# A recurrent unit's input projection: half of its columns by a seven-product scheme

**Trace summary.** The page is one execution under the profiler, slowest core; times in us unless marked ns, Lnnn a source line. Parts: engine busy times, 40 slices in busy tenths (PEclk is TensorE's granted clock), DMA queues, the critical chain, the costliest instruction groups (busy, mean ns, idle before and its releaser), DMA issues.

```text
span 2882.7 us, 41911 instructions
## 1 busy us (share of the span) xinstructions
PE 2837.2 (98%) x17485; PEld 2422.1 (84%) x17485; DVE 1873.5 (65%) x2657; ACT 755.2 (26%) x1409; POOL 349.6 (12%) x382
## 2 busy tenths in 40 slices
PE   9999999999999999999999999999999999999999
PEld 8888888888678888888788888888888867888888
DVE  5577765466677774554766588888545435888753
ACT  1513410023532430012456621111010373211201
POOL 0312000120003000010033210111110021111101
PEclk9999999999999999999999999999999999999999
DMA  4222232322012313121200132222222100222320
GB/s 147 71 88 88 74 102 67 95 76 86 30 48 71 117 59 117 59 91 45 64 3 4 32 103 88 88 88 81 81 88 88 59 1 30 88 88 88 110 80 31
DMA packets 190055, 209.87 MB, mean 73 GB/s; under 512 B 9524, under 2 KB 182668, under 8 KB 189868
## 3 DMA queue, kind: packets, MB, share of 16 engines
q1 hardware_dynamic: 189676, 207.11, 22.3%
q10 hardware_dynamic: 192, 0.08, 0.0%
HBM read 205.04 MB, written 2.10 MB: 72 GB/s over the span
## 4 chain that ended last, share of the span: by engine, by line
PE 91%; DVE 5%; ACT 2%; issue 1%; POOL 0%; DVEq 0%; ACTq 0%; POOLq 0%
PE pp L277 57%; PE pp L497 9%; PE pp L151 7%; PE pp L275 3%; PE pp L3685 2%; PE pp L2891 1%; DVE arena L360 1%; PE pp L1947 1%; PE pp L2874 1%; PE pp L3662 1%; PE pp L2402 1%; PE pp L3719 1%; PE pp L2845 1%; PE pp L1971 1%; PE pp L1958 1%
## 5 line engine op out<-in xcount | busy, mean ns | idle before, releaser
L277 PE MATMUL pp<-arena 128*128 128x256 f32 (+2 forms) x7952 | 1741.6, 381 | 8.4 <-DVE arena L1579 2.2
L277 PEld LDWEIGHTS pp<-arena 128*128 128x128 f32 x7952 | 1506.4, 190 | 241.3 <-issue 5.8
L497 PE MATMUL pp<-arena 128*128 128x256 f32 x1248 | 269.7, 379 | 0.0
L497 PEld LDWEIGHTS pp<-arena 128*128 128x128 f32 x1248 | 236.7, 190 | 32.8
L372 ACT COPY arena<-pp 128x512 f32<-128x512 f32 (+2 forms) x54 | 31.4, 582 | 678.9 <-PE pp L277 575.2
L151 PE MATMUL pp<-arena 128*128 128x256 f32 (+2 forms) x928 | 204.7, 382 | 1.5 <-DVE arena L1302 1.5
L151 PEld LDWEIGHTS pp<-arena 128*128 128x128 f32 (+1 forms) x928 | 172.6, 186 | 32.3 <-DMA arena<-in_lru_w_in_dram 1.6
L1324 POOL TENSOR_TENSOR sq<-sq 128x512 f32<-128x512 f32 (+2 forms) x41 | 70.4, 1717 | 827.7 <-ACT sq L1315 824.6
L3441 ACT ACTIVATE arena<-arena,par 128x528 f32<-128x528 f32 (+1 forms) x88 | 67.5, 814 | 380.4 <-DVE arena L3473 380.4
L360 DVE TENSOR_TENSOR arena<-arena 128x256 f32<-128x256 f32 (+8 forms) x148 | 153.5, 1056 | 5.6 <-POOL arena L3517 2.4
L3517 POOL TENSOR_TENSOR arena<-arena 128x528 f32<-128x528 f32 (+1 forms) x44 | 70.8, 1608 | 489.0 <-DVE arena L3485 489.0
(11 more groups left out here) (430 smaller groups left out, 3146.2 us busy)
## 6 DMA issues: line engine op xcount, KB each, us to landing
arena<-in_ffn_up_dram SPq DMA_DIRECT2D x44, 1024.0 KB, 5.1
arena<-in_mlp_w_dram SPq DMA_DIRECT2D x40, 1024.0 KB, 6.1
arena<-in_mlp_w_dram SPq DMA_DIRECT2D x48, 512.0 KB, 4.5
arena<-in_ffn_down_dram SPq DMA_DIRECT2D x16, 1408.0 KB, 7.4
arena<-in_fox_w_in_dram SPq DMA_DIRECT2D x12, 1024.0 KB, 5.3
arena<-in_lru_w_in_dram SPq DMA_DIRECT2D x8, 1024.0 KB, 6.6
arena<-in_lru_w_out_dram SPq DMA_DIRECT2D x4, 1024.0 KB, 5.0
arena<-in_fox_w_out_dram SPq DMA_DIRECT2D x4, 1024.0 KB, 5.3
```

Source lines behind the costliest of these rows:

```text
L277: return pe.matmul(k.pp[seventh(k, name, n, i) % NB][:, j, 0:hw], stationary[i][:, kk, j * P:(j + 1) * P], moving[i][:, kk, :], start=kk = ...
L497: mm = pe.matmul(bank[:, j * GW:(j + 1) * GW], w[:, kk, j * P:(j + 1) * P], x[:, kk, :], start=first and j == 0 and kk == 0, stop=kk == 1, ...
```

**Starting point.**

- time, median of 3 runs: 2885.43 us (2882.29 to 2888.17)
- the profiled execution: own time, span: 2884.47 us, 2882.7 us
- TensorE busy: 2837.2 us (98%)
- VectorE busy: 1873.5 us (65%)
- ScalarE busy: 755.2 us (26%)
- GpSimd busy: 349.6 us (12%)
- mean granted TensorE clock: 0.998
- chain that ended last, by engine: PE 91%, DVE 5%, ACT 2%, issue 1%

**Reference program.**

```python
u = h @ w_in                                   # 512 x 1024 @ 1024 x 2048
gate_branch, x_branch = jnp.split(u, 2, axis=-1)
xc = causal_depthwise_conv(x_branch, conv_w, conv_b)
r = jax.nn.sigmoid(einsum(xc, w_r) + b_r)      # 16 blocks of 64
i = jax.nn.sigmoid(einsum(xc, w_i) + b_i)
...
_, hs = lax.associative_scan(combine, (a, bt), axis=1)
y = gelu(gate_branch) * hs
return y @ w_out
```

**Patch.** The x branch's first four tiles stay as they were. The last four are made by seven products of 8 matmuls (`lru_x1`). GpSimd makes the four weight sums, in the memory of `lgate`; VectorE makes the four input sums, in the memory of `lT`, ahead of the first tile's eviction; ScalarE keeps the first product; VectorE combines the products, multiplies by `rs`, and convolves tiles 4 and 5 ahead of the last quarter and 6 and 7 behind it. The diff:

```diff
@@ -1464,7 +1464,8 @@
     t0, hw = META, SEQ // 2
     w_in, w_out = k.A["lru_w_in"][0], k.A["lru_w_out"][0]
     hb = k.h_base
-    plan_product(k, "lru_x", w_in, [(D, 2 * D)], "dve")
+    plan_product(k, "lru_x", w_in, [(D, D + 2 * GW)], "dve")
+    plan_seven(k, "lru_x1", w_in, [(D + 3 * GW, D + 2 * GW)])
     k.psum.add("params_rest", ["act"])
     k.psum.add("lru_ri", ["act"] * (2 * KT))
     plan_product(k, "lru_gate", w_in, [(0, D)], "dve")
@@ -1473,7 +1474,16 @@
     T_ = [k.ring[:, 0:KH, KT + i, 0:hw] for i in range(3)]
     S_ = [k.work(i * KH * GW, KH, GW) for i in range(3)]
     to, uo = (k.work(3 * KH * GW + i * 2 * hw, 2, hw) for i in range(2))
+    xsum_s, xin_s = weight_steps(k, 1), input_steps(k, 4)
     osum_s, oin_s = weight_steps(k, 2), input_steps(k, 4 * KH)
+    X = k.h[:, :, 1 + t0:1 + TOK]
+
+    def quarter_of(buffer, i):
+        return buffer[:, 2 * i:2 * i + 2, :].rearrange("p a b -> p (a b)").rearrange("p (t n) -> p t n", t=KH)
+
+    Tx = [quarter_of(k.lT, i) for i in range(4)]
+    Sx = [quarter_of(k.lgate, i) for i in range(3)]
+    tx, ux = (halves(k.lgate[:, 6 + i, :]) for i in range(2))
     c16 = k.small[:, 32:40]
     gr, gg = (k.psum.base[n] for n in ("lru_ri", "lru_gate"))
     xb, xc, r, i, T, gate = k.xb, k.xc, k.lr, k.li, k.lT, k.lgate
@@ -1487,6 +1497,12 @@
 
     def pe(e):
         product(e, k, "lru_x", h_tile(k, t0), h_wait(e, k, hb))
+
+        def ready_x(i, kk):
+            if i in NEEDS:
+                xin_s.wait(e, NEEDS[i])
+
+        product_seven(e, k, "lru_x1", X, Sx, Tx, hw, ready_x, xsum_s)
         turn_other_rows(e, k)
         e.wait_ge(k.wri_loaded, 64)
         for f in range(KT):
@@ -1516,6 +1532,7 @@
         e.activation(le, la, ACT.Exp, scale=-1.0).then_inc(lam_s, 1)
         e.wait_ge(lam_s, 2)
         e.activation(la, le, ACT.Ln, bias=1.0).then_inc(lam_s, 1)
+        keep_first(e, k, "lru_x1", 0, tx, hw)
         g = k.psum.base["params_rest"]
         filled(e, k, g)
         freed(k, g, e.copy(k.par[:, P:5 * P], k.pp[g % NB][:, 0, :]))
@@ -1552,12 +1569,11 @@
         e.tensor_scalar(c8, le, 8.0, None, ALU.mult).then_inc(lam_s, 1)
         e.tensor_scalar(nc8, le, -8.0, None, ALU.mult).then_inc(lam_s, 1)
         e.tensor_scalar(c16, le, 16.0, None, ALU.mult).then_inc(lam_s, 1)
+        e.wait_ge(k.h_ready, hb + KT)
+        input_sums(e, X, Tx, 0, KH, hw, xin_s, 0)
         e.wait_ge(made, 1)
-        for f in range(KT):
-            g = tile(k, "lru_x", f)
-            filled(e, k, g)
-            freed(k, g, e.tensor_tensor(halves(xb[:, f, 3:3 + SEQ]), k.pp[g % NB][:, :, 0:hw], halves(k.rs[:, 0:SEQ]), ALU.mult))
-            was_read(e, k, g)
+
+        def convolved(f):
             link(e, k, e.tensor_scalar(xc[:, f, :], xb[:, f, 0:SEQ], pcol(k, "conv_w0", f), pcol(k, "conv_b", f),
                                        ALU.mult, ALU.add))
             for j in range(1, 4):
@@ -1566,6 +1582,32 @@
                 if j < 3:
                     link(e, k, op)
             op.then_inc(conv, 1)
+
+        def x_add(e, quarter, w, y, op, g):
+            f, c = pair_tile(quarter, 1), 3 + quarter[1] * hw
+            out = xb[:, f:f + 2, c:c + hw]
+            ins = e.tensor_tensor(out, w, y, op)
+            if g is None:
+                link(e, k, ins)
+            else:
+                freed(k, g, ins)
+                was_read(e, k, g)
+            link(e, k, e.tensor_tensor(out, out, by_token(k, quarter, hw), ALU.mult))
+
+        for f in range(4):
+            g = tile(k, "lru_x", f)
+            filled(e, k, g)
+            freed(k, g, e.tensor_tensor(halves(xb[:, f, 3:3 + SEQ]), k.pp[g % NB][:, :, 0:hw], halves(k.rs[:, 0:SEQ]), ALU.mult))
+            was_read(e, k, g)
+            convolved(f)
+
+        def two_convolved(e):
+            for f in (4, 5):
+                convolved(f)
+
+        combine(e, k, "lru_x1", 0, tx, ux, hw, x_add, late=two_convolved)
+        for f in (6, 7):
+            convolved(f)
 
         def scan(f):
             e.wait_ge(m2_s, f + 1)
@@ -1605,6 +1647,8 @@
 
     def pool(e):
         e.memset(xb[:, :, 0:3], 0.0).then_inc(made, 1)
+        weight_sums(e, k, "lru_x1", 0, Sx, xsum_s, 0)
+        weight_sums(e, k, "lru_x1", 0, Sx, xsum_s, 1)
         for f in range(KT):
             was_read(e, k, gr + 2 * f + 1)
             e.wait_ge(conv, f + 1)
```

**Predicted.** TensorE was taken to set the time, with VectorE following tile by tile. Saving 3.5 us, waits of 3.6 and 2.8 us: about +3 us, 2888.5 us, between 2884 and 2895; chances: faster 0.04, same 0.72, slower 0.24.

**After the run.** Run time stayed within half a per cent, up by 0.24%.

The changed kernel takes 2892.87 us (median of 12 runs, 2888.94 to 2895.83) against 2886.68 us (12 runs, 2882.28 to 2889.12) for the kernel before on the same chip: ratio 1.0024, 95% interval 1.0017 to 1.0031, so about 6.2 us slower (4.9 to 8.9 us by the interval). The profiled execution took 2893.22 us, with a span of 2889.9 us and a mean granted clock of 0.997.

The account below looks back on a forecast made before the run.

Parts of the forecast that it names:

- The saving: Second half of the projection: 64 matmuls become 56, at 0.434 us each, so 3.5 us of TensorE go.
- The front wait: Before tile 3: input sums (4.9 us) delay tile 0's eviction past 1.3 us of slack; TensorE waits 3.6 us for its bank.
- The back wait: After the turned rows and one gate pair: TensorE waits 2.8 us for the last product's bank, read only after two convolutions.
- two convolutions of 2.9 us: VectorE after the sixth product: part of 8.5 us, with three operations of about 0.7 us and the eviction itself.
- The sum -3.5 + 3.6 + 2.8: Matmuls saved, wait before tile 3 and wait at the gates: about +3 us in all, giving 2888.5 us.
- The strongest way to be slower: GpSimd's weight sums still running slow VectorE's input sums from 4.9 to 11.7 us, time 2895 us; chance of slower overall 0.24.
- Nothing later gives the delay back: After the gates: the gate product runs straight after, so the delay of about 3 us stays to the end.

**Why the prediction was right in direction and short in size.**

**The main cause.** The change is slower by 6.2 us because it makes TensorE wait twice for VectorE, and because TensorE's clock falls to its lower level with each wait. In the trace the first wait costs 3.55 us and the low clock behind it 1.79 us; the second wait costs 4.10 us and the low clock behind it 2.8 us (the last seven of the eight pairs of gate matmuls in 14.95 us in place of 12.2); the eight matmuls saved give 3.51 us back. That is 8.7 of the 8.96 us by which the gate branch's product begins later, and some 2 us of these are regained far behind. With the input sums moved behind the convolution of tile 1, one convolution in place of two ahead of the last quarter, and GpSimd's products of the input gate held until the last convolution, only one wait of 0.32 us was left, and the same seven products made the kernel faster than before: 2882.19 against 2886.09 us, ratio 0.9988 (0.9979 to 0.9997).

**The saving: right.** It was put at 3.5 us from 0.434 us a matmul; the seven products took 24.17 us where four tiles took 27.68 us.

**The front wait: right.** Four input sums were costed at 4.9 us and took 4.87 us; TensorE was to wait 3.6 us for the bank of tile 0, the first of the four plain tiles, which tile 3 needs, and tile 3 began 3.55 us late. With the input sums moved behind the convolution of tile 1, and nothing else changed, the kernel took 2886.27 us, a ratio of 1.0005 (0.9995 to 1.0014) to before in place of 1.0024.

**The back wait: right in mechanism, undersized.** The last product's bank is read only after two convolutions; the wait for it was to be 2.8 us and was 4.10 us. The mis-sized term is the "two convolutions of 2.9 us": the second took 0.54 + 3.29 us, since the first gate pair had by then released GpSimd's product of the input gate, and one step of 0.75 us beside it took 1.72 us. That is about 1 of the 1.3 us; the rest is a gap of 0.14 us ahead of the next matmul, and roundings. The Trainium skill, "GPSIMD Engine Reference", section "Key points", says that GpSimd shares its SBUF interfaces with VectorE and contends with VectorE instructions that have two SBUF inputs; the trace agrees, 1715 ns at most against a median of 752 ns for that step.

**The step that was missing: the clock.** The sum -3.5 + 3.6 + 2.8 counted TensorE's work at full speed on both sides of each wait. The granted clock fell to 0.50 after TensorE had stood 3.4 us without work, and again with the wait of 4.1 us, and that made 1.8 + 2.8 = 4.6 us, more than the forecast of the whole change. It was tested by itself: with useless matmuls in both waits, and VectorE as late as ever, the clock stayed at 1.00 and the gate branch's product began 4.5 us sooner, counted from tile 2. This is read from the trace; the times alone do not settle it, with a ratio to before of 1.0019 (1.0010 to 1.0029) against 1.0024 (1.0017 to 1.0031). The Trainium skill, "TensorE: Matmul & The Clock Gate", section "HAM oscillation — how this bites in real kernels", tells of a kernel in which every wait for a DMA throttles TensorE, so that the next tile's work starts at the lower clock; the trace agrees for waits on VectorE, with 0.50 behind both, though at the front the first 0.6 us of tile 3 still ran at 1.00.

**The strongest way to be slower: it did not occur.** GpSimd's weight sums were to slow the input sums if they still ran; they ended by 31.8 us, 1.3 us before the input sums began.

**"Nothing later gives the delay back": nearly.** The product began 8.96 us late and the profiled span is 7.2 us longer; two places far behind the change regained about 1 us each. The cause of this stays open: each is seen in single traces only.

**Sum and range.** The stretch from tile 2 to the gate branch's product was forecast 3 us longer and was 8.96 us longer in the trace; 4.6 us of the difference is the clock and 1.3 us the back wait. The measured 2892.87 us lies in the range of 2884 to 2895 us, but that is luck: the upper end had been drawn for the slowed input sums, which did not occur, and the clock, which took their place, stood in no term.

**What to carry to other kernels.**

Where one engine is busy throughout, a saving on it is worth only what its followers leave of it: cost the new work of the follower, find the buffer that it frees late, and sum the wait. Then add the clock: here waits of TensorE of 2.9 to 4.1 us were paid for a second time, with 1.5 to 3.2 us, by the matmuls behind them, and a few matmuls of no use in the gap, or better the same work in an order without the gap, take that part away. Ask also what a VectorE step, such as a convolution, will run beside once it is put later: here GpSimd's products turned a wait that had been removed into another one.

**What the runs showed of the hardware.**

- The same wait does not always cost the same clock: behind 4.10 us the seven gate pairs took 14.95 us in one kernel and 13.85 us in another, against 12.2 us at full speed. In the first the clock fell about 1.1 us before the wait ended, in the second about 0.5 us after.
- VectorE's three convolution steps took 2.33 us alone, 3.29 us beside one product of GpSimd and 4.98 us beside several; the `tensor_scalar` ahead of them, with one tensor input, took 0.55 us alone and 1.50 us beside several. GpSimd's own product took 1.27 us in the kernel before, 1.26 us beside one convolution and 1.54 us each (7.70 / 5) beside several. VectorE's reciprocal, with one input, took 3.35 us both alone and beside GpSimd's weight sums.
- In three of the five experiments' traces tiles 0 and 1 took 15.7 us in place of 14.1, with a mean granted clock of 0.90 from 13 to 30 us, though those kernels do the same work there. Stage times were counted from tile 2 for that reason.
